# Weight pieces of two heads' columns, a shorter store plan, and no planned hold for the exponentials

### What is the reference?

```python
h = rms_norm(x, norm_g[l])
z = h @ w_in[l]                                  # (B,S,8*1024)
xa, ga, q, f_pre, i_in, gb, gm = jnp.split(z, SPLITS, axis=-1)
xa = causal_depthwise_conv(xa, conv_w[l], conv_b[l])
ya = rg_lru(xa, ...)                             # a scan over time, with exponentials
out_a = (ya * jax.nn.silu(ga)) @ proj_a[l]
f = lb + (1.0 - lb) * jax.nn.sigmoid(f_pre)
o = hgrn2_chunked(heads(silu(q)), heads(1.0 - f), heads(i_in), heads(log(f)))
out_b = (rms_norm(o, hg_norm_g[l]) * jax.nn.silu(gb)) @ proj_b[l]
g_a, g_b = jnp.split(jax.nn.sigmoid(gm + b_merge[l]), N_BRANCH, axis=-1)
x = rms_norm(x + (g_a * out_a + g_b * out_b) @ w_out[l], final_norm_g)
```

### What does the change do?

A piece of weights now has 2048 values in a row and serves two groups of eight matmuls (or four of the eight k of a token-major product); WS has six slots and WT four, so both rings keep their size. The store plan has period three, in tiles 1, 2 and 3. The scheduler's hold before the exponentials is set to 0 and its margin for going on with the other functions to 300 ns. The two q groups of a step now come before its two f groups. The packing on the host and the loads of `i` and `wo` follow the new pieces.

```diff
-NWS = 12
+NWS = 6
...
-STORE_PLAN = (3, 2, 1, 3, 2, 3, 1, 2, 3, 0, 3, 2, 1, 3, 2, 1, 3, 2, 1)
+STORE_PLAN = (3, 2, 1)
...
-PIECES = [(n, m) for n in FM for m in range(8)] + [(n, e) for n in TM for e in range(8)]
+PIECES = [(n, e) for n in FM + TM for e in range(4)]
...
-    TABLE_IDLE = 600.0
+    TABLE_IDLE = 300.0
     LE_BATCH = 2500.0
-    LE_HOLD = 6000.0
+    LE_HOLD = 0.0
...
-    dram["wbf"] = nc.dram_tensor("wbf", [NP, 128, 1024], BF16, kind="Internal").ap()
+    dram["wbf"] = nc.dram_tensor("wbf", [NP, 128, 2048], BF16, kind="Internal").ap()
...
-        r_WS = ring("WS", NWS, [128, 8, 128], BF16)
-        r_WT = ring("WT", 8, [128, 2, 512], BF16)
+        r_WS = ring("WS", NWS, [128, 8, 256], BF16)
+        r_WT = ring("WT", 4, [128, 4, 512], BF16)
...
             if tile > st:
-                P.emit("sp", lambda e: e.dma_start(out=flat, in_=dram["wbf"][k]), [b_WBF[k]], [b], dma_sem=sems[0][i], cost=450.0, nbytes=1 << 18)
+                P.emit("sp", lambda e: e.dma_start(out=flat, in_=dram["wbf"][k]), [b_WBF[k]], [b], dma_sem=sems[0][i], cost=450.0, nbytes=1 << 19)
             else:
                 hold = XF[0:1] if not nload else groups[-LOOK:][:1] if len(groups) >= LOOK else ()
-                early = "early" if len(nload) < 20 else None
+                early = "early" if len(nload) < 10 else None
                 nload[k] = 1
-                P.emit("pool", lambda e: e.dma_start(out=flat, in_=dram["wpk"][k]), [], [b], dma_sem=sems[1][i], cost=560.0, nbytes=1 << 19,
+                P.emit("pool", lambda e: e.dma_start(out=flat, in_=dram["wpk"][k]), [], [b], dma_sem=sems[1][i], cost=560.0, nbytes=1 << 20,
                        after=hold, chain=early)
                 if tile == st:
-                    P.emit("sp", lambda e: e.dma_start(out=dram["wbf"][k], in_=flat), [b], [b_WBF[k]], dma_sem=sems[2][i], cost=450.0, nbytes=1 << 18)
+                    P.emit("sp", lambda e: e.dma_start(out=dram["wbf"][k], in_=flat), [b], [b_WBF[k]], dma_sem=sems[2][i], cost=450.0, nbytes=1 << 19)
...
         def group_fm(name, m, tile, src, src_bufs):
-            T, b = load_piece(name, m, r_WS, s_ws, tile)
+            if m % 2 == 0:
+                live["w", name, tile, m // 2] = load_piece(name, m // 2, r_WS, s_ws, tile)
+            T, b = live["w", name, tile, m // 2]
+            cols = slice((m % 2) * 128, (m % 2 + 1) * 128)
             ps = Bank("d")
             for k in range(8):
-                P.emit("pe", lambda e, k=k: e.matmul(ps.f32, T[:, k, :], src(k), start=(k == 0), stop=(k == 7)),
+                P.emit("pe", lambda e, k=k: e.matmul(ps.f32, T[:, k, cols], src(k), start=(k == 0), stop=(k == 7)),
                        [b] + src_bufs(k), [ps], cost=217.0, chain="dense")
...
-            for a in cur:
-                S += [(q_group,) + a, (f_group,) + a]
+            S += [(q_group,) + a for a in cur] + [(f_group,) + a for a in cur]
```

More of the change, by code:

```diff
@@ L375, in build_nc @@
     dram["xt"] = nc.dram_tensor("xt", [NTILES, 128, NCH, TT], F32, kind="ExternalInput").ap()
-    dram["wpk"] = nc.dram_tensor("wpk", [NP, 128, 1024], F32, kind="ExternalInput").ap()
+    dram["wpk"] = nc.dram_tensor("wpk", [NP, 128, 2048], F32, kind="ExternalInput").ap()
     dram["rg_wx"] = nc.dram_tensor("rg_wx", [128, 8, 128], F32, kind="ExternalInput").ap()
@@ L466, in _build @@
         s_ws = [[sem("ws%d_%d" % (q, i)) for i in range(NWS)] for q in range(3)]
-        s_wt = [[sem("wt%d_%d" % (q, i)) for i in range(8)] for q in range(3)]
+        s_wt = [[sem("wt%d_%d" % (q, i)) for i in range(4)] for q in range(3)]
         s_xr = [sem("ld_x%d" % i) for i in range(4)]
@@ L580, in group_tm @@
             for k in range(8):
-                T, b = W[k // 2]
-                P.emit("pe", lambda e, T=T, k=k: e.matmul(ps.f32, src(k), T[:, k % 2, :], start=(k == 0), stop=(k == 7)),
+                T, b = W[k // 4]
+                P.emit("pe", lambda e, T=T, k=k: e.matmul(ps.f32, src(k), T[:, k % 4, :], start=(k == 0), stop=(k == 7)),
                        [b] + src_bufs(k), [ps], cost=217.0, chain="dense")
@@ L687, in i_load @@
         def i_load(tile, h):
-            live["wi", tile, h] = [load_piece("i", h * 4 + g, r_WT, s_wt, tile) for g in range(4)]
+            live["wi", tile, h] = [load_piece("i", h * 2 + g, r_WT, s_wt, tile) for g in range(2)]
         def i_group(tile, h, j):
@@ L792, in wo_load @@
         def wo_load(tile):
-            live["wo", tile] = [[load_piece("wo", h * 4 + g, r_WT, s_wt, tile) for g in range(4)] for h in range(2)]
+            live["wo", tile] = [[load_piece("wo", h * 2 + g, r_WT, s_wt, tile) for g in range(2)] for h in range(2)]
         def wo_group(tile, j, h):
@@ L930, in _pack_weights @@
              "wo": np.asarray(inp["w_out"], np.float32)[0]}
-    out = np.empty((NP, 128, 1024), np.float32)
+    out = np.empty((NP, 128, 2048), np.float32)
     for n, (name, e) in enumerate(PIECES):
@@ L934, in _pack_weights @@
         if name in FM:
-            out[n] = W[:, e * 128:(e + 1) * 128].reshape(8, 128, 128).transpose(1, 0, 2).reshape(128, 1024)
+            out[n] = W[:, e * 256:(e + 1) * 256].reshape(8, 128, 256).transpose(1, 0, 2).reshape(128, 2048)
         else:
-            h, g = e // 4, e % 4
-            out[n] = W[g * 256:(g + 1) * 256, h * 512:(h + 1) * 512].reshape(2, 128, 512).transpose(1, 0, 2).reshape(128, 1024)
+            h, g = e // 2, e % 2
+            out[n] = W[g * 512:(g + 1) * 512, h * 512:(h + 1) * 512].reshape(4, 128, 512).transpose(1, 0, 2).reshape(128, 2048)
     return out
```

### What does the profiler show before the change?

How to read it: one execution, slowest core, us unless ns; L and a number is a source line. 1 busy time by engine, 2 the same in 40 slices (tenths; PEclk the granted TensorE clock), 3 DMA queues, 4 the chain that set the end, 5 groups by cost and what they waited for, 6 DMA issues and landing times.

```text
span 1474.9 us, 27203 instructions; the slowest of 8 cores (1459.7 to 1474.9 us)
## 1 busy us (share of the span) xinstructions
PE 1380.3 (94%) x7328; PEld 660.7 (45%) x7328; DVE 1020.4 (69%) x1861; ACT 992.5 (67%) x2109; POOL 391.7 (27%) x708
## 2 busy tenths in 40 slices
PE   5877899988999899999999999999999999999896
PEld 1333444434444344444444444444444444444442
DVE  5667656677766767677777767669776687777644
ACT  2677666767667576677777666767776677777741
POOL 3233334443433333221212221023211131111200
PEclk9989999999999999999999999999999999999998
DMA  9899889999999999997878566473666557543731
GB/s 188 132 206 158 121 119 171 208 199 191 192 197 226 204 211 224 216 245 237 223 199 222 152 213 208 133 225 114 212 197 166 176 160 209 167 139 108 251 100 58
DMA packets 129749, 268.33 MB, mean 182 GB/s; under 512 B 14528, under 2 KB 14656, under 8 KB 128704
## 3 DMA queue, kind: packets, MB, share of 16 engines
q1 hardware_dynamic: 90144, 189.23, 40.9%
q0 software_dynamic: 39456, 77.35, 34.9%
HBM read 304.01 MB, written 39.85 MB: 233 GB/s over the span
## 4 chain that ended last, share of the span: by engine, by line
PE 84%; DMA 7%; ACT 3%; issue 3%; DVE 2%; POOL 1%; SPq 0%; DVEq 0%; POOLq 0%; ACTq 0%
PE PS L573 62%; PE PS L582 14%; DMA WT<-wpk 5%; PE PS L761 1%; PE PS L726 1%; PE PS L621 1%; PE PS L723 1%; PE PS L744 1%; PE PS L759 1%; PE PS L618 1%; PE PS L778 1%; DMA XR<-x 1%; DMA XR<-xt 1%; DMA WT<-wbf 1%; PE PS L543 0%
## 5 line engine op out<-in xcount | busy, mean ns | idle before, releaser
L573 PE MATMUL PS<-HT,WS 128*128 128x512 bf16 x3584 | 837.1, 383 | 8.6 <-ACT QT L651 4.5
L573 PEld LDWEIGHTS PS<-HT,WS 128*128 128x128 bf16 x3584 | 349.0, 98 | 404.0 <-issue 26.2
L563 POOL DMA_DIRECT2D WS<-wpk x217 | 119.6, 554 | 359.3 <-PE PS L573 235.5
L607 DVE SCALAR_TENSOR_TENSOR XC<-XA,PAR,XC 128x512 f32<-128x512 f32 x192 | 141.9, 745 | 2.1
L582 PE MATMUL PS<-WT,GB 128*128 128x512 bf16 x512 | 125.0, 386 | 7.3 <-DMA WT<-wpk 7.2
L727 DVE TENSOR_TENSOR ATT<-PS,MSK 128x512 bf16<-128x512 f32 x64 | 44.1, 689 | 125.4 <-PE PS L726 111.1
L582 PE MATMUL PS<-WT,HT 128*128 128x512 bf16 x512 | 119.9, 387 | 7.8 <-DMA WT<-wbf 4.2
L492 POOL TENSOR_SCALAR SMALL<-SMALL 128x4 f32<-128x4 f32 (+1 forms) x103 | 44.2, 429 | 286.8 <-ACT SQJ L766 188.9
L573 PE MATMUL PS<-SGB,WS 128*128 128x512 bf16 x512 | 116.0, 379 | 1.6 <-DMA WS<-wpk 1.6
L573 PE MATMUL PS<-SG,WS 128*128 128x512 bf16 x512 | 115.1, 379 | 0.0
L493 POOL TENSOR_TENSOR SMALL<-SMALL,NHALF 128x4 f32<-128x4 f32 (+1 forms) x103 | 105.3, 1023 | 13.1
(11 more groups left out here) (113 smaller groups left out, 2220.3 us busy)
## 6 DMA issues: line engine op xcount, KB each, us to landing
WS<-wbf SPq DMA_DIRECT2D x359, 256.0 KB, 3.4
WS<-wpk POOLq DMA_DIRECT2D x217, 256.0 KB, 9.5
XR<-x SPq DMA_DIRECT2D x60, 512.0 KB, 7.4
WT<-wbf SPq DMA_DIRECT2D x80, 256.0 KB, 4.8
wbf<-WS SPq DMA_DIRECT2D x72, 256.0 KB, 7.5
y<-XR SPq DMA_DIRECT2D x32, 512.0 KB, 5.2
WT<-wpk POOLq DMA_DIRECT2D x48, 256.0 KB, 12.9
HT<-xt POOLq DMA_DIRECT2D x7, 1024.0 KB, 12.2
```

Source lines behind the costliest of these rows:

```text
L563: P.emit("pool", lambda e: e.dma_start(out=flat, in_=dram["wpk"][k]), [], [b], dma_sem=sems[1][i], cost=560.0, nbytes=1 << 19, after=hold, ...
L573: P.emit("pe", lambda e, k=k: e.matmul(ps.f32, T[:, k, :], src(k), start=(k == 0), stop=(k == 7)), [b] + src_bufs(k), [ps], cost=217.0, ch ...
L607: dve(lambda e, k=k: e.scalar_tensor_tensor(C[:, :], X[:, k:k + TT], par(P_CW + 8 * k + m), C[:, :], ALU.mult, ALU.add), [bX, bC, b_PAR], ...
```

### What were the times without the change?

| | before |
|---|---|
| median of 3 runs | 1480.3 us (1476.88 to 1648.75) |
| the profiled execution, its time | 1476.48 us |
| its span, slowest core | 1474.9 us |
| PE busy | 1380.3 us (94%) |
| DVE busy | 1020.4 us (69%) |
| ACT busy | 992.5 us (67%) |
| POOL busy | 391.7 us (27%) |
| moved by the core's DMA engines | 268.33 MB in 129749 packets |
| q1, SyncE's queue | 90144 packets, 189.23 MB, 40.9% of 16 engines' span |
| q0, GpSimd's queue | 39456 packets, 77.35 MB, 34.9% |

### Did it help?

Run time stayed within half a per cent, down by 0.49%.

The changed kernel takes 1470.5 us (median of its runs) against 1476.9 us of the kernel before on the same chip: a ratio of 0.9951, with a 95% interval of 0.9934 to 0.9968. That is 7 us less, measurable and well within 2%. The profiled execution took 1470.47 us, with a span of 1468.9 us on its slowest core.

A forecast was written before the change was run, and what follows sets the result against it. TensorE was taken to set the pace over most of the run, with idle time at the front, where the DMA engines are nearly full. From 1480 us, 9 us less KT waiting and 0 us for larger pieces gave 1471 us, range 1449 to 1496.

The forecast's parts named there:

- Dropping the planned hold wins 9 of the 35.8 us that TensorE waits on KT.: TensorE's KT waits, mostly in the first 185 us: exponentials move forward past copies, winning 9 of 35.8 us.
- Longer rows and coarser waits cancel: 0 us, plus or minus 8.: Weight loads: longer rows against larger pieces landing later in six slots; net 0 us, plus or minus 8.
- The comparison of a lead of 17 us with a median landing of 9.5 us: Weight slots: looking ten groups ahead at 1.73 us each gives 17 us of lead or more, against 9.5 us to land.
- Table loads: ScalarE's function table loads: claimed to stay at 64, because the order of the functions is chained.
- The strongest way to the other side: Late half megabyte pieces with nearly full DMA: about 3 us on some twenty loads, 1540 us; slower: chance 0.08.
- The store plan and the order of q and f: Parts of the change that were given no term of their own in the forecast's sum.

The follow-up runs named there:

- run 7: Not a label: in "the run 7 us less than 1477" it is the changed kernel's measured run against the kernel before, 1470.5 us, ratio 0.9951.

### Why was the prediction right on the time and wrong on its terms?

**The main cause.** The change is two effects of opposite sign. The scheduler's two settings (hold 0, margin 300 ns) alone take the kernel from 1477.1 to 1451.0 us, 26 us less. The half megabyte pieces in six slots give 18 us of that back: with all of the change but the size of the pieces the kernel took 1452.2 us, with them 1470.5. The predicted 1471 us was met by luck: one term was too small by 17 us and another by 18 us of the other sign. (The forecast was 9 us less than 1480, the run 7 us less than 1477.)

**"Dropping the planned hold wins 9 of the 35.8 us that TensorE waits on KT."** This step failed in size. The direction and the place were right, but 23 of the 35.8 us were won and not 9: with the settings alone the waits on KT fell to 12.8 us. The prediction judged the hold by the first step of the first tile, where the table was loaded at once, and took it for a pause. It was also room in the order. In the second step the scheduler had put the squares of the next tile's x rows between the exponentials; ScalarE stood 4.1 us before the first of them for a row that had not landed, with L634 behind it at 93.99 us instead of 89.08, and the next table came at 104.0 us. Without the hold it came at 92.2 us, 11.8 us earlier. Shorter waits on KT in the third and fourth step (1.9 us where it had been 7.4, none where it had been 3.2) go with the rest, and by 225.7 us of the old kernel the lead was 22.6 us; which of the moved instructions shorten these two was not traced. The DMA engines, nearly full up to 555 us, were kept busier too: 171 GB/s in the first 185 us against 161, a share of 0.97 against 0.91. At the last table load the lead was 26.6 us. The size could have been seen beforehand: played through with its own costs, the scheduler in the kernel file plans 1424 us for the kernel before, 1394 with the hold alone at 0, and 1424 with the margin alone at 300 ns. It is no good for every part: it plans 4 us for the large pieces (1408 against 1404), which measured 18, and 9 us for the plan and the order of q and f, which measured 1.

**"Longer rows and coarser waits cancel: 0 us, plus or minus 8."** This step failed outright: they cost 18 us with the new settings, and with the old settings the large pieces (and the short plan and the new order of q and f) took 1489.1 us, 0.75% more than before. The comparison of a lead of 17 us with a median landing of 9.5 us looked at the weights alone, and the harm was done to the other queue. From 84 to 112 us the large weight pieces landed in a median of 12.9 us where small ones took 16.2, but the next tile's x rows in 16.1 us where they took 11.5. (Table loads, which the prediction put at 64, are 68 in both kernels; nothing in the sum hangs on it.)

**What the large pieces cost, and how much of it is settled.** That the size of the pieces costs 18 us is shown; how it splits is shown in part. The larger share, 8 to 12 us by the ratios, goes with the single large transfer. With the six double slots kept and every piece moved in two packed halves, the ratio to the kernel before was 0.987 against 0.9951 with whole pieces, 12 us less. (The times as they stand differ by 0 to 7 us only; each half had a buffer of its own and the order differed somewhat.) What held the x rows is seen in the queues: from 92 to 103 us weights and x rows went packet for packet (309 to 311, and 499 to 480 with small pieces), a weight packet of twice the size held an engine for a mean of 379 instead of 200 ns, and the x rows got 1.14 MB through instead of 1.76. ScalarE then waits 9.7 us for the rows where it waited 1.8, and the attention's copies stand behind its squares. The changed kernel loses 8.1 us between its eighth and ninth table load; with small pieces and the rest of the change it is 0.1 us. Another 10 us are lost between the 14th and the 18th, where the lead falls from 13.6 to 5.5 us while it grows from 22.2 to 24.1 with small pieces. TensorE has stops of 5.3 us (on XCB, the cast output of the convolution) and 3.8 us (on pb's weights) there, and its granted clock was 0.50 and 0.59 from 290 to 300 us.

In the same 11 us the doubled transfers ran beside the x rows, and the core's rate was 211 GB/s instead of 245: in this stretch the measurement decides against larger ones.

The coarser slots are the smaller part: twelve small slots with two waits added, so that they came free in pairs in an otherwise unchanged order, took 1456.8 us, a ratio of 0.985 against 0.9821, some 4 us with intervals that overlap. What the order for six slots costs beyond that is not settled. Large transfers put in the order of single slots gave 0.9903 (0.9867 to 0.9938), half way between the changed kernel and the small transfers used in pairs: 8 us for the size and 7 us for the order, with intervals that just touch. But packed halves in the order of six slots gave 0.987, against 0.985 for small pieces in that of single ones, 3 us for the order. Nor was it isolated how far the two stops on pb's weights (9.4 and 3.8 us) come from the size and how far from the order, or why the DMA engines are less busy with large pieces (0.86 and 0.93 of the first two stretches against 0.96 and 1.01).

**The strongest way to the other side** was named as late half megabyte pieces with full DMA engines, 3 us on each of some twenty loads. Late pieces came, but in two stops and in the waits for x rows, 18 us in all and not 60. And the DMA engines were not fuller than before, but less busy.

**The store plan and the order of q and f** were left at nothing in the sum. With them and the settings the kernel took 1452.2 us, without them 1451.0: right.

### What carries over to other kernels?

Where a planner fixes the order of an engine, look at what it may put into a pause: here the squares, which depended on loads and stood in the middle of a block that others waited for, cost 5.6 us of waits on x rows and some 4 us of their own. Closing that room gave 11.8 of the 26 us here, at one place. Where a planner comes with the kernel, its own spans before and after are worth a look (here 30 us for the hold, measured 26), though it misses what its costs don't hold. Price a larger transfer by what it does to the other queue in the stretch where both are at work (here x rows that landed in a median of 16.1 us instead of 11.5, from 84 to 112 us), not by the median time to landing of its own kind (10.1 us instead of 9.5). And when a change has several parts, compare its landmarks (here the table loads) with runs of single parts before believing a small total: this one was -26 and +18.

### What did the runs show of the hardware?

- From 92 to 103 us the two DMA queues moved about as many packets each (309 to 311 with large pieces, 499 to 480 with small ones); with 4 KB weight packets the x rows had 1.14 of 2.31 MB, with 2 KB ones 1.76 of 2.67 MB, in the same 11 us.
- Rows spread in memory cost 1.1% here: moving every other 4 KB of the float32 weights (2 KB of the stored copies) instead of a packed block took the kernel from a ratio of 0.987 to 0.9982, with an unchanged order of instructions.
- Two slots of 256 KB less (ten instead of twelve) took 26 us, 13.7 of them by the eighth table load, where the scheduler again put the squares ahead of it: this is the order's price more than the memory's.
- A stop of TensorE was followed by a lower granted clock: in the changed kernel it stood for 5.3 us up to 290.3 us, with a clock of 1.00 up to 285; from 290 to 295 us the granted clock was 0.50 and from 295 to 300 us, after another 3.8 us of waiting, 0.59, and then 1.00 again. With all but the size of the pieces there was no such stop in this stretch, and the clock was 1.00 throughout.
